# Level products of three mixers over 64 of 128 columns, with the rest of one tile cleared on GpSimd

## What was changed

`older` and `newer` take the first and the second half of each pair of blocks, so 64 of 128 columns as 3D access patterns with runs of the block's size. In the first mixer the products, ScalarE's copies and VectorE's subtractions act on that half. U's newer columns are cleared by GpSimd, since U is also the stationary operand; a wait on it is added before the correcting products. In the gated mixers the score products of the six levels move and write the newer queries only.

```diff
+                size = LEVELS[len(LEVELS) - 1 - n]
...
-                        mm = nc.tensor.matmul(bank(4, 2)[:, c:c + P], mt[:, c:c + P], m1_X[:, c:c + P],
-                                              start=True, stop=True)
+                        mm = nc.tensor.matmul(older(bank(4, 2)[:, c:c + P], size), mt[:, c:c + P],
+                                              older(m1_X[:, c:c + P], size), start=True, stop=True)
...
+                pe.wait_ge(*G[st].at(f"cleared{n}"))
...
-                            nc.tensor.matmul(bank(6, 2)[:, c:c + P], m1_Y[:, c:c + P], m1_U[:, c:c + P],
-                                             start=True, stop=True)
-                        mm = nc.tensor.matmul(bank(0, 2)[:, c:c + P], m1_U[:, c:c + P], m1_Y[:, c:c + P],
-                                              start=True, stop=True)
+                            nc.tensor.matmul(older(bank(6, 2)[:, c:c + P], size), m1_Y[:, c:c + P],
+                                             older(m1_U[:, c:c + P], size), start=True, stop=True)
+                        mm = nc.tensor.matmul(newer(bank(0, 2)[:, c:c + P], size), m1_U[:, c:c + P],
+                                              newer(m1_Y[:, c:c + P], size), start=True, stop=True)
...
-                    nc.scalar.activation(m1_U[:, half * 512:(half + 1) * 512], bank(4 + half), ACT.Copy)\
-                        .then_inc(*s.step())
+                    nc.scalar.activation(older(m1_U[:, half * 512:(half + 1) * 512], size),
+                                         older(bank(4 + half), size), ACT.Copy).then_inc(*s.step())
...
+                if n > 1:
+                    pool.wait_ge(*E[st].at(f"Z{n - 1}_1"))
+                nc.gpsimd.memset(newer(m1_U, LEVELS[len(LEVELS) - 1 - n]), 0.0).then_inc(*g.step())
+                g.name(f"cleared{n}")
...
-                        nc.vector.tensor_tensor(m1_X[:, c], m1_X[:, c], bank(6 + half), ALU.subtract)\
-                            .then_inc(*v.step())
-                    nc.vector.tensor_tensor(m1_Y[:, c], m1_Y[:, c], bank(half), ALU.subtract).then_inc(*v.step())
+                        x = older(m1_X[:, c], size)
+                        nc.vector.tensor_tensor(x, x, older(bank(6 + half), size), ALU.subtract).then_inc(*v.step())
+                    y = newer(m1_Y[:, c], size)
+                    nc.vector.tensor_tensor(y, y, newer(bank(half), size), ALU.subtract).then_inc(*v.step())
...
-                    mm = nc.tensor.matmul(inst(bank(b0, 2), h, t), x.keys(k, h)[:, ts], x.head(q, h)[:, ts],
-                                          start=True, stop=True)
+                    mm = nc.tensor.matmul(part(inst(bank(b0, 2), h, t)), x.keys(k, h)[:, ts],
+                                          part(x.head(q, h)[:, ts]), start=True, stop=True)
...
-            scores(pe, x, f"r{n}", k, q, bank_of(f"r{n}"))
+            scores(pe, x, f"r{n}", k, q, bank_of(f"r{n}"),
+                   (lambda ap: newer(ap, LEVELS[n - 1])) if n else lambda ap: ap)
```

More of the change, by code:

```diff
@@ L209, in per_head, with older, newer @@
             return ap.rearrange("p (h t) -> p h t", h=H4)
+        def older(ap, size):
+            return ap.rearrange("p (b i) -> p b i", i=2 * size)[:, :, 0:size]
+        def newer(ap, size):
+            return ap.rearrange("p (b i) -> p b i", i=2 * size)[:, :, size:2 * size]
         def inst(ap, h, t):
@@ L2170, in decayed, with scores @@
                 return z, z
[L2172 to L2178, removed]
         def parity(ap, par):
             return ap[:, par * 512:(par + 1) * 512]
-        def scores(pe, x, name, k, q, b0):
+        def scores(pe, x, name, k, q, b0, part=lambda ap: ap):
             for h in range(H4):
```

## The program it belongs to

```python
# first block: a unit lower triangular system per head and chunk
L = jnp.where(strict, jnp.einsum('bhncd,bhnjd->bhncj', k_beta, k) * decay, 0.0)
uw = lax.linalg.triangular_solve(eye + L, rhs, left_side=True, lower=True, unit_diagonal=True)
...
# second block: scores with a decay of their own for each pair of tokens
diff = gc[:, :, :, None, :] - gc[:, :, None, :, :]
decay = jnp.exp(jnp.where(mask, diff, -jnp.inf))
scores = jnp.einsum('bhid,bhjd,bhijd->bhij', qc, kc, decay)
```

## Where the time went without the edit

| what | value |
|---|---|
| time, median of three | 2209.19 us (2207.77 to 2211.51) |
| the profiled execution: time, span | 2209.11 us, 2207.3 us |
| granted TensorE clock, mean | 0.947 |
| 135 to 151 us: PE, DVE, ACT, POOL busy | 12.20, 5.95, 2.47, 4.84 us of 16 |
| 151 to 168 us: PE, DVE, ACT, POOL busy | 13.28, 6.52, 2.39, 1.75 us of 17 |
| granted clock in 118:135, in 135:151, in 151:168 | 0.90, 1.00, 1.00 |

### Profiler output for the unedited kernel

How to read it: one execution, slowest core, us unless ns; L and a number is a source line. 1 busy time by engine, 2 the same in 40 slices (tenths; PEclk the granted TensorE clock), 3 DMA queues, 4 the chain that set the end, 5 groups by cost and what they waited for, 6 DMA issues and landing times.

```text
span 2207.3 us, 39168 instructions
## 1 busy us (share of the span) xinstructions
PE 2026.3 (92%) x17207; PEld 1289.1 (58%) x17207; DVE 602.1 (27%) x1024; ACT 492.0 (22%) x667; POOL 230.9 (10%) x95
## 2 busy tenths in 40 slices
PE   9979887877787898999989899999999999999997
PEld 9878643433343898899989783433343433343334
DVE  4752311111111752544485531010000010000002
ACT  4521221121122442433455320000000000000001
POOL 5620000000000650000165000000000000000000
PEclk9999788888888899999999999999999999999999
DMA  8221499999999431356633326999999999999993
GB/s 317 94 98 45 200 424 424 424 424 425 424 423 415 177 115 58 98 189 193 219 143 118 150 115 235 388 392 419 418 419 414 385 416 419 418 419 418 419 418 127
DMA packets 134764, 653.06 MB, mean 296 GB/s; under 512 B 9824, under 2 KB 32480, under 8 KB 89440
## 3 DMA queue, kind: packets, MB, share of 16 engines
q1 hardware_dynamic: 134624, 650.95, 74.0%
HBM read 649.86 MB, written 1.05 MB: 295 GB/s over the span
## 4 chain that ended last, share of the span: by engine, by line
PE 71%; DMA 16%; DVE 8%; ACT 3%; issue 1%; SPq 0%; DVEq 0%; ACTq 0%
PE psum L1870 17%; DMA ring<-in_w_down 15%; PE psum L1933 9%; PE psum L1876 5%; PE psum L526 5%; PE psum L525 5%; PE psum L527 5%; PE psum L689 4%; PE psum L1664 3%; PE psum L1938 3%; PE psum L2189 2%; PE psum L1897 2%; PE psum L1853 1%; PE psum L1621 1%; DMA ring<-in_moe_w_down 1%
## 5 line engine op out<-in xcount | busy, mean ns | idle before, releaser
L1870 PE MATMUL psum<-ring,arena 128*32 128x384 f32 (+1 forms) x3584 | 368.4, 542 | 5.9 <-DVE arena L2115 4.3
L589 POOL TENSOR_TENSOR ring_r<-ring,ring_r 128x1024 fp32r<-128x1024 f32 x86 | 218.9, 2564 | 958.4 <-ACT ring_r L579 958.4
L527 PE MATMUL psum<-ring_r 128*128 128x256 f32 x944 | 267.0, 283 | 0.0
L1870 PEld LDWEIGHTS psum<-ring,arena 128*32 128x32 f32 x3584 | 114.5, 110 | 223.7 <-issue 213.3
L1933 PE MATMUL psum<-ring,arena 128*32 128x512 f32 x1600 | 198.1, 597 | 4.6 <-DMA ring<-in_moe_w_down 4.6
L527 PEld LDWEIGHTS psum<-ring_r 128*128 128x128 f32 x944 | 180.6, 191 | 0.0
L525 PE MATMUL psum<-ring_r 128*128 128x256 f32 x608 | 176.9, 291 | 0.5 <-POOL ring_r L589 0.4
L526 PE MATMUL psum<-ring_r 128*128 128x256 f32 x608 | 173.1, 285 | 0.0
L2078 DVE TENSOR_TENSOR arena<-arena,psum 128x512 f32<-128x512 f32 (+1 forms) x42 | 23.7, 616 | 503.4 <-PE psum L1876 357.1
L1621 PE MATMUL psum<-ring,arena 128*32 128x512 f32 x1024 | 140.4, 700 | 20.0 <-DMA ring<-in_w_up 20.0
L1643 PE MATMUL psum<-arena 64*128 64x256 f32 x272 | 100.9, 545 | 45.7 <-ACT arena L1703 45.5
(11 more groups left out here) (410 smaller groups left out, 2789.1 us busy)
## 6 DMA issues: line engine op xcount, KB each, us to landing
ring<-in_w_gate SPq DMA_DIRECT2D x64, 1024.0 KB, 16.2
ring<-in_w_down SPq DMA_DIRECT2D x32, 2048.0 KB, 21.0
ring<-in_w_up SPq DMA_DIRECT2D x64, 1024.0 KB, 20.3
ring<-in_moe_w_gate SPq DMA_DIRECT2D x64, 1024.0 KB, 21.7
ring<-in_moe_w_down SPq DMA_DIRECT2D x64, 1024.0 KB, 19.7
ring<-in_moe_w_up SPq DMA_DIRECT2D x48, 1024.0 KB, 18.9
ring<-in_moe_w_gate SPq DMA_DIRECT2D x64, 768.0 KB, 19.6
ring<-in_moe_w_up SPq DMA_DIRECT2D x48, 768.0 KB, 18.8
```

The costliest lines, as they stand in the source:

```text
L527: return nc.tensor.matmul(out, al, bh, start=False, stop=stop, **kw)
L589: eng.tensor_tensor(lo[:, :, c], w[:, :, c], w_hi[:, :, c].bitcast(F32), ALU.subtract)\
L1870: mm = nc.tensor.matmul(bank(b0 + j)[n * MORE:(n + 1) * MORE, 0:Q], z_Xg[:, x:x + MORE], w[:, (2 * h + j) * Q:(2 * h + j + 1) * Q], start= ...
```

## Forecast, written ahead of the run

The first mixer's levels were taken as a serial chain of TensorE products, VectorE subtractions and the next U. Gains of 2.4, 0.6 and 0.3 us sum to about 3.3 us: 2206 us, 2203 to 2210 in 8 cases of 10.

## On the chip

Run time went up by 1.0%.

| | before | after |
|---|---|---|
| median | 2207.45 us (6 runs, 2204.0 to 2211.51) | 2230.04 us (6 runs, 2227.49 to 2231.28) |
| the profiled execution: time, span | 2209.11, 2207.3 us | 2228.4, 2225.5 us |
| granted TensorE clock, mean | 0.947 | 0.934 |

The ratio is 1.0101 (95% interval 1.0088 to 1.0114): the change makes the kernel 1% slower. The loss is in the first mixer. From the first correcting product to the end of the product that follows the last level, the kernel before took from 135.86 to 169.24 us, 33.38 us; the changed one takes from 137.15 to 189.68 us, 52.53 us, which is 19.15 us more. The long run of output products that ends the mixer starts at 215.23 us instead of 194.78, so 20.45 us later (1.29 us of it was there before the first correction), and the last down-projection of the first experts starts 19.8 us later, at 729.7 instead of 709.9.

A forecast was written before the change was run, and what follows sets the result against it.

The forecast's parts named there:

- The products gain no pace: First mixer's levels and second block's score rounds: halving moved columns leaves weight loads, so pace stays 0.22 us; no gain.
- VectorE's tail shrinks: First mixer's levels, subtractions after the products: each loses about 0.27 us, 9 x 0.27 = 2.4 us.
- Ten products end sooner: First mixer: the last product of a group ends in 219 against 275 ns; ten such ends add 0.6 us.
- A few score rounds gain 0.3 us: Second block: perhaps a few score rounds that VectorE waits for end sooner, gaining 0.3 us.
- GpSimd's clearing costs nothing: First mixer: clearing starts with the subtractions, has about 3.3 us until products need it; no cost given.
- The clock stays at 1.00: First mixer, 135 to 168 us: the sum of 3.3 us gained includes no loss of TensorE's granted clock.
- the strongest way to the other side: First mixer: TensorE at half clock doubles 25.5 us of work, near 2232 us; slower by over 0.2% has chance 0.09.
- The precedent that it took for the pace: Line 943: 64 columns against 128x128 f32 weights advance by 0.22 us, as line 898 does with 128.
- The rivals: Theories after the traces: interleaved patterns; stretch entry or GpSimd's clearing and wait; second block's score products. No chances given.

## Afterwards

### Why the prediction was wrong

The main cause of the slowdown is TensorE's granted clock. With level products that move 64 columns it falls from 1.00 (2.4 GHz) to 0.50 (1.2 GHz) in the first level, at 138.2 us, and stays there until the levels are over, at 189.4 us. With these products alone put back to 128 columns the clock stayed at 1.00 and the kernel took 2207.69 us, against 2207.06 before and 2230.04 with the change.

- *The products gain no pace, because each still loads 128x128 weights.* Right as to the pace: while the clock was still at 1.00 the narrow product advanced at 0.22 us, as with 128 columns. That the loads set this pace was not tested by itself. The page "TensorE: Matmul & The Clock Gate" of the Trainium skill, section "LDWEIGHTS (loading the stationary operand)", says that a weight load's time goes by the weights' columns and gives columns / 1.2 in ns; for 128 columns that is an estimate of 107 ns a load. The trace agrees at full clock, where an f32 product, two instructions with a load each, advances by 0.22 us; at half clock it does not, the same two take 0.43 us.
- *VectorE's tail shrinks by 0.27 us a subtraction, 2.4 us in all.* Right in size: 0.69 + 0.61 became 0.42 + 0.34 us a level. With full-width products the levels became 2.64 us shorter in the trace; in the whole time, 0.9996 of before (0.9983 to 1.0009), that is not resolved.
- *Ten products end sooner, 0.6 us.* Less, as far as it was seen: with the first level alone at full width one narrow level ran wholly at clock 1.00, and it took 6.47 us against 6.53 for a wide one, half of what two such ends would give.
- *A few score rounds gain 0.3 us.* Wrong in its direction: the stretch of the second block's score rounds took 511.4 us with narrow products and 509.2 with wide ones, and its granted clock was 0.96 instead of 0.97.
- *GpSimd's clearing costs nothing.* Right: it takes 0.54 us a level, and it was still there in the kernel with full-width level products, which lost nothing.
- *The clock stays at 1.00.* This step failed, and it was the unspoken ground of the whole sum. It had been named as the strongest way to the other side, with 2232 us, and given a chance of 0.09 with all other ways to a slower kernel. That price was near the mark: it had 25.5 us of TensorE's work double, and the levels took 52.53 us with narrow products against 30.74 with only these put back to 128 columns, 21.79 more (19.15 more than before the change, since VectorE's gain comes off). In a level U went from 2.02 to 3.65 us, and the corrections nearly doubled.
- *Why it was held unlikely.* The prediction gives no reason. The precedent that it took for the pace, products of 64 columns in the part of the mixer behind the levels (line 943), ran at clock 1.00 and at 0.22 us before, and still does after the change. But these stand among products of 128 and 256 columns, whereas the levels have none but narrow ones. The row was good evidence for the pace and no evidence for the clock.

The busy time in the records did not announce the fall. With the first level alone at full width the narrow level behind it ran at clock 1.00 with TensorE busy for 5.54 of 6.47 us, and the clock fell as it ended; a wide level, with 5.60 of 6.53 us busy and the same 0.93 us idle, kept 1.00. Nor did work without a gap bring the clock back: from 144.27 to 154.75 us the changed kernel had products all the time and stayed at 0.50. The same page, section "Part 1: The HAM clock gate (the "warmup" mystery)", has the throttled clock as the default that activity releases, and has the throttle return when the engine idles. The clock's two levels agree with the trace; idle time alone does not explain this fall, since it was the same 0.93 us where the clock stayed. How the products have to be mixed for the clock to stay was not tried.

The rivals are out. The same 128 columns through interleaved patterns with runs of 2 to 32 elements kept clock 1.00 (2204.97 us, one run). With only the first of five levels at full width the clock held through that level and a narrow one, and fell as the third began (2220.22 us, one run), so the fall follows the narrow products. The wait ahead of the first correcting product does not do it alone: behind full-width products 1.78 and 1.89 us of it left the clock at 1.00, and in the changed kernel it was 1.21. With full-width score products in the second block and narrow level products the kernel took 2228.29 us, so the scores do not carry the loss. Of the change of the medians, 22.6 us, the levels are 19.15 and the score rounds some 2.2; small shifts elsewhere stay open.

### What to carry to other kernels

Fewer moved columns brought no gain in pace here, where every product loads 128x128 f32 weights of its own: 0.22 us with 64 as with 128. Look for a row of the narrow shape in the same trace first. Where they become all that TensorE does in a stretch, they can cost the clock, as here (1.00 to 0.50), so a precedent has to show the clock in such a stretch, not only the pace among wider products. Among projections, too, the narrow score products lost some 2.2 us. Leave the products wide, and narrow what reads their results: copies and subtractions shrank here without a cost, and a level took 6.53 us instead of 7.12 in the trace, though the whole time does not resolve it.

### What was not expected of the hardware

A TensorE whose records show hardly a gap can run at half clock for tens of microseconds: 0.50 from 138.2 to 189.4 us, with 15.13 of 17 us busy between 151 and 168. Two levels at clock 1.00 with the same busy time in the records, 5.54 us with 64 columns and 5.60 with 128, were followed by 0.50 in one kernel and by 1.00 in the other. Products whose moving operand and result lie in runs of two f32 elements cost next to nothing against plain rows: they advance by 0.23 us instead of 0.22, and from runs of four on by 0.22.
